# Mixer stage: GpSimd's key work starts later and in smaller pieces, and small steps of VectorE and ScalarE change places

### What is the reference?

```python
x = x + 0.5 * swiglu(rmsnorm(x, norm_ffn1[l]), w_ffn1_in[l], w_ffn1_out[l])
h = rmsnorm(x, norm_mix[l])
qa, ka, va, qb_, kb, vb, qc, kc, vc, gate_logits = jnp.split(h @ w_in[l], split_points, axis=-1)
y_a = mixer_a(...)   # 8 heads: q and k are normed, turned by axial_rope, then softmax(q k^T) v
y_b = mixer_b(...)   # 8 heads: windowed softmax with a bias and a sink
y_c = mixer_c(...)   # 4 heads, two softmaxes each: attn = p[..., 0] - lam * p[..., 1]; o = rmsnorm(attn v)
branches = jnp.einsum('bsnw,nwd->bsnd', ys, w_branch[l])
merged = jnp.sum(sigmoid(gate_logits) * branches, axis=2)
x = x + merged @ w_out[l]
x = x + 0.5 * swiglu(rmsnorm(x, norm_ffn2[l]), w_ffn2_in[l], w_ffn2_out[l])

# A's queries and keys: rmsnorm and rotation, here done as (v * turn0 + w * turn1) * (1 / root of the mean square)
q = axial_rope(rmsnorm(q, qg), rope)
k = axial_rope(rmsnorm(k, kg), rope)
```

### Which lines change?

- `column_units` results are copied out of PSUM by ScalarE ahead of half i + 7 rather than i + 6.
- VectorE weighs a branch half ahead of the half named in a table; only the entry 42 moves, from 46 to 47.
- In the second phases of C and of B (ph 1 and 5), the last remainder of `maxima` is made between the two halves of the heads rather than behind both.
- `mean_keys` goes ahead of `maxima(1)`, `scale_values` ahead of `maxima(2)`.
- GpSimd waits for the third `probs_normed` (the first pair of heads divided in C's second phase) before it begins the products, and does the addition and the scaling in four pieces each.

```diff
+        weighed_ahead_of = {36: 32, 38: 34, 44: 40, 47: 42, 56: 52, 58: 54}
...
-                    if i - 6 in column_units:
-                        evacuate(i - 6)
+                    if i - 7 in column_units:
+                        evacuate(i - 7)
...
-                    if i - 4 in branch_units:
-                        weigh(i - 4)
+                    if i in weighed_ahead_of:
+                        weigh(weighed_ahead_of[i])
...
-                for half in halves_of[branch]:
+                for n, half in enumerate(halves_of[branch]):
+                    if n == 1 and ph in (1, 5):
+                        to(at_scores[ph] + 4)
...
             norm_probs(0)
             outputs(0)
+            mean_keys()
             maxima(1)
-            mean_keys()
             norm_probs(1)
             to(at_probs[1] + 2)
             invert_keys()
             outputs(1)
             norm_values()
+            scale_values()
             maxima(2)
-            scale_values()
             norm_probs(2)
...
             wait(pool, self.gated, 4)
+            wait(pool, self.probs_normed, 3)
             for n, h in ((0, slice(0, 8)), (1, slice(8, 10))):
...
             pool.wait_ge(self.ge.sem, self.ge.count)
-            then(pool.tensor_tensor(v, v, w, ALU.add))
+            fives = [(t, slice(h, h + 5)) for t in range(TT) for h in (0, 5)]
+            for t, h in fives:
+                pool.tensor_tensor(v[:, t, h, :], v[:, t, h, :], w[:, t, h, :], ALU.add).then_inc(*self.ge.up())
+            pool.wait_ge(self.ge.sem, self.ge.count)
             wait(pool, self.inverted, 1)
-            pool.tensor_tensor(v, v, bc(a_ri.rearrange("p (t h) -> p t h", t=TT), HD), ALU.mult).then_inc(*self.keys_normed.up())
+            for t, h in fives:
+                last = pool.tensor_tensor(v[:, t, h, :], v[:, t, h, :], bc(a_ri[:, 10 * t + h.start:10 * t + h.stop], HD), ALU.mult)
+            last.then_inc(*self.keys_normed.up())
```

### Where does the old version spend its time?

One profiled execution on the slowest core, in us unless ns is written; L12 is line 12 of the kernel. 1 busy time (PEld: TensorE's weight loads), 2 busy tenths in 40 slices (PEclk: granted clock), 3 DMA queues, 4 the chain that ended last, 5 costly groups with the idle time before them and its releaser, 6 DMA issues.

```text
span 2899.1 us, 55899 instructions
## 1 busy us (share of the span) xinstructions
PE 2644.0 (91%) x23862; PEld 1748.5 (60%) x23862; DVE 1399.3 (48%) x2042; ACT 981.5 (34%) x1705; POOL 188.1 (6%) x195
## 2 busy tenths in 40 slices
PE   8999999999999999999999989899999989766676
PEld 6877777878877778875433333344788865332332
DVE  6776767877867767543110001424777763000001
ACT  4435655444446645431100100212455542000000
POOL 0102000000002000000000000002243310000000
PEclk9999999999999999999999999999899999987877
DMA  8764345766763348544899999713000017999998
GB/s 306 276 256 174 121 146 224 297 261 252 300 230 137 139 165 308 215 150 167 352 422 420 422 421 421 304 66 115 17 17 11 11 45 286 421 421 421 421 420 337
DMA packets 103994, 716.95 MB, mean 247 GB/s; under 512 B 11948, under 2 KB 14380, under 8 KB 19800
## 3 DMA queue, kind: packets, MB, share of 16 engines
q1 hardware_dynamic: 93016, 663.75, 57.9%
q10 hardware_dynamic: 10752, 49.81, 4.5%
HBM read 711.65 MB, written 1.86 MB: 246 GB/s over the span
## 4 chain that ended last, share of the span: by engine, by line
PE 62%; DMA 20%; DVE 12%; ACT 3%; issue 2%; SPq 0%; ACTq 0%; DVEq 0%
DMA weight_ring<-in_stream 20%; PE banks L2168 9%; PE banks L668 6%; PE banks L670 6%; PE banks L669 6%; PE banks L1109 3%; PE banks L1998 3%; PE banks L1111 3%; PE banks L1110 3%; PE banks L2533 3%; PE banks L2577 2%; PE banks L2973 1%; PE banks L2059 1%; DVE split_high L1486 1%; DVE split_high L665 1%
## 5 line engine op out<-in xcount | busy, mean ns | idle before, releaser
L2168 PE MATMUL banks<-weight_ring,scratch 128*32 128x256 f32 (+1 forms) x4256 | 557.3, 505 | 147.0 <-DMA weight_ring<-in_stream 145.5
L2168 PEld LDWEIGHTS banks<-weight_ring,scratch 128*32 128x32 f32 (+1 forms) x4256 | 184.0, 129 | 500.4 <-DMA weight_ring<-in_stream 256.6
L665 DVE TENSOR_TENSOR split_high<-weight_ring,split_high 128x1024 fp32r<-128x1024 f32 x198 | 242.8, 1238 | 124.1 <-ACT split_high L660 121.9
L660 ACT CAST split_high<-weight_ring 128x1024 fp32r<-128x1024 f32 x198 | 206.8, 1052 | 273.3 <-PE banks L670 198.5
L2319 DVE TENSOR_TENSOR scratch<-scratch,banks 128x512 f32<-128x512 f32 (+1 forms) x32 | 17.7, 555 | 558.8 <-PE banks L2168 558.8
L1486 DVE TENSOR_TENSOR split_high<-weight_ring,split_high 128x1024 fp32r<-128x1024 f32 x128 | 161.3, 1271 | 115.6 <-ACT split_high L1368 115.5
L668 PE MATMUL banks<-split_high,features_low 128*128 128x512 f32 x480 | 189.9, 396 | 0.2 <-DVE resid L701 0.2
L670 PE MATMUL banks<-split_high,features_high 128*128 128x512 f32 x480 | 187.1, 390 | 0.0
L669 PE MATMUL banks<-split_high,features_high 128*128 128x512 f32 x480 | 186.8, 389 | 0.0
L1368 ACT CAST split_high<-weight_ring 128x1024 fp32r<-128x1024 f32 x128 | 133.5, 1052 | 137.7 <-PE banks L1111 131.9
L2228 ACT ACTIVATE scratch<-banks 128x512 f32<-128x512 f32 (+1 forms) x32 | 15.7, 490 | 469.0 <-PE banks L2168 469.0
(11 more groups left out here) (454 smaller groups left out, 4846.4 us busy)
## 6 DMA issues: line engine op xcount, KB each, us to landing
weight_ring<-in_stream SPq DMA_DIRECT2D x628, 1024.0 KB, 9.8
scratch<-in_kept ACTq DMA_DIRECT2D x24, 1024.0 KB, 8.5
scratch<-in_pair_rows ACTq DMA_DIRECT2D x8, 448.0 KB, 3.6
scratch<-in_kept ACTq DMA_DIRECT2D x6, 512.0 KB, 5.6
scratch<-in_lora ACTq DMA_DIRECT2D x2, 1536.0 KB, 8.9
front<-in_gain_rows ACTq DMA_DIRECT2D x5, 512.0 KB, 4.0
bias<-bias_rows SPq DMA_DIRECT2D x1, 2304.0 KB
scratch<-in_routing ACTq DMA_DIRECT2D x1, 1040.5 KB, 5.0
```

What stands on the lines that cost most here:

```text
L660: act.copy(split[i % 4][0], source(i)).then_inc(*self.rounded.up())
L665: dve.tensor_tensor(lo, source(i), hi.bitcast(F32), ALU.subtract).then_inc(*self.rest.up())
L2168: last = pe.matmul(self.psum[q * M:(q + 1) * M, (GATE, UP, DOWN)[part], 0:W], left, w[j][:, q * W:(q + 1) * W], start=(k == 0), stop=(k == ...
```

### How fast was the old version?

| what | value |
|---|---|
| median of 3 runs | 2899.9 us |
| the profiled execution's own time | 2901.04 us |
| its span | 2899.1 us |
| TensorE busy in the span | 2644.0 us (91%) |
| VectorE, ScalarE, GpSimd busy | 1399.3, 981.5, 188.1 us |
| TensorE waiting for a remainder (L1486) ahead of the products of L1109, both layers | 11.0 us, 10 times |
| first layer, 280 to 300 us: TensorE busy, granted clock | 16.52 of 20 us, 0.94 |
| first layer, 300 to 380 us: TensorE busy | 79.86 of 80 us |
| first layer, 380 to 400 us: TensorE busy, granted clock | 17.12 of 20 us, 0.91 |
| one 128x512 product (L1109 to L1111) in those stretches | 0.39 us, and 0.63 us for some time after a longer wait |

### What was expected?

TensorE was taken to bound the kernel in a mixer; each layer loses about 5.3 us at the keys and gains 4.3 near 390 us, 2 to 3 us lost in both layers: 2902.5 us, 8 in 10 between 2895 and 2910.

### Faster or slower?

The edit hardly moved the run time (+0.28%).

With the change the kernel takes 2908.3 us (median of 11 runs, 2902.71 to 2911.41) against 2899.98 us for the kernel before (11 runs, 2894.03 to 2904.56). The ratio is 1.0028, 95% interval 1.0019 to 1.0037: slower by 0.28%, about 8 us. The profiled execution took 2907.54 us, its span is 2905.6 us (2899.1 before).

The account below looks back on a forecast made before the run.

Parts of the forecast that it names:

- the forecast's own slow case: A's keys: VectorE and GpSimd hold each other up more, keys come near 312 us, the time is 2909 us.
- GpSimd would start near 291 us, have 16.7 us of work and 1 to 2 us more because VectorE works beside it, and the keys would be ready near 309 to 310.: GpSimd's key work: begins near 291 us, 16.7 us plus 1 to 2, so keys ready near 309 to 310.
- the 1 to 2 us of company: GpSimd's key work: about 1 to 2 us longer because VectorE's remainders run beside it.
- TensorE would come to the transposes near 301 us instead of 305.92.: Keys' transposes: GpSimd idle near 284 us, earlier mean and remainder let TensorE arrive near 301 us, not 305.92.
- Near 390 us a remainder no longer made behind a weighing would give 4.3 us a layer.: Near 390 us: waits of 2.43 and 0.45 us and slow products after them go, about 4.3 us.
- A layer would lose 5.3 us at the keys, the second like the first.: Keys' transposes: start 3.5 us later, low clock behind costs about 1.6 us; about 5.3 us lost per layer.
- the forecast of 1 us a layer: Whole layer: 5.3 us lost at the keys, 4.3 gained near 390 us, about 1 us lost.

Follow-up runs that it names:

- late part alone: Kernel before, plus only A's second-half weighing moved from half 46 to 47 and the remainder between the maxima's halves in B's second phase: 2896.94 us, ratio 0.9973.

### Why was the prediction right in its direction and short in its size?

The main cause: the new wait makes GpSimd begin A's key work at 290.1 us instead of 272.4, with 20 us of work ahead, so the keys are ready at 310.2 us in the first layer, while TensorE stands at their transposes from 300.1 on. The change without this one wait took 2886.83 us, where the kernel before took 2905.17 on the same chip; the wait alone, put into the kernel before, made it 17 us slower. Everything else in the change, taken together, gains.

The forecast was 2902.5 us, 2.6 above the kernel before; measured were 8.3 above. Its range (2895 to 2910 us) held the time by 1.7 us, and the time is over 0.2% slower, which had been given 0.27, not within 0.2%, which had been given 0.59. The outcome is close to the forecast's own slow case: VectorE and GpSimd hold each other up more, the keys come near 312, the time is 2909 us.

- *GpSimd would start near 291 us, have 16.7 us of work and 1 to 2 us more because VectorE works beside it, and the keys would be ready near 309 to 310.* The start was right, the work was mis-sized: it took 20.1 us. TensorE stood 10.1 us in both layers, where the forecast's own moments make 8 to 9. The keys' 310.2 us looks right by luck: the profiled execution was 0.9 us ahead of the one before already when the first mixer began, so counted from the mixer's first transposes as in that execution GpSimd began at 291.0 and ended at 311.1.
- *The same step, the 1 to 2 us of company.* GpSimd's first sixteen products took 10.49 us, against 7.04 before and 6.11 where GpSimd starts early in the changed kernel. Read one by one, five of the sixteen took 1.23 to 1.44 us, all the others 0.24 to 0.73. Each of the five ran beside a VectorE instruction with two inputs in SBUF (four remainders and one multiplication) and ended 0.1 to 0.3 us behind it. Before, two products were held like that, and one in the changed kernel without the wait. So a hold cost a product about 1 us, and the new start put three more of them into GpSimd's path. This is read from the traces; the remainders were not moved away by a run.

Timeline of the changed kernel, first layer: a remainder, the product held beside it, and a product of the same shape with no remainder beside it:

```profile
291.05 1.47 DVE L1487 TENSOR_TENSOR split_high<-weight_ring,split_high 128x1024 fp32r<-128x1024 f32 x1
291.40 1.44 POOL L1672 TENSOR_TENSOR scratch<-scratch,small 128x128 f32<-128x128 f32 x1
294.20 0.45 POOL L1672 TENSOR_TENSOR scratch<-scratch,small 128x128 f32<-128x128 f32 x1
```

The Trainium skill, in "SBUF — State Buffer", section "Who interferes with whom", says that a GpSimd instruction that reads SBUF and a VectorE instruction with two inputs in SBUF, or in a mode of two ports, as scalar steps can be, exclude each other for a whole instruction. These rows agree for two inputs. The trace of before agrees for a scalar step: VectorE's four-element one (the last step of a maximum), begun at 284.28 us, ended at 286.90, and GpSimd's addition ended at 286.88.

- *TensorE would come to the transposes near 301 us instead of 305.92.* Right: 300.1, or 301.0 without those 0.9 us. The forecast credited this to GpSimd keeping out of VectorE's way, to the mean moved ahead and to the remainder made earlier. The first of the three was not needed: with GpSimd started early, but its addition in four pieces, the four-element step took 0.55 us (2.62 before, 0.17 with the wait) and TensorE came at 299.5.
- *Near 390 us a remainder no longer made behind a weighing would give 4.3 us a layer.* Nearly right: 3.9 and 3.8 us in the traces; this late part alone, put into the kernel before, made it 8 us faster.
- *A layer would lose 5.3 us at the keys, the second like the first.* This term was mis-sized. It was added up from transposes 3.5 us later and 1.6 us of low clock behind them (which make 5.1, not 5.3). In the first layer, counted from the mixer's first transposes (those of branch C), the keys' transposes started 5.2 us later, since GpSimd's work was longer. The low clock cost 1.4, and 0.8 came back behind it (sixteen later transposes took 1.91 us instead of 2.57): 5.8 us. In the second layer these are 6.8, 2.3 and 0.8: 8.3 us. The forecast worked from the first layer, whose trace before held slow products near 298 us (0.63 us each) ahead of the keys, so there a drop of the clock went when a new one came. In the second layer of that profile, after nearly the same short waits, the products kept their 0.39 to 0.40 us, so there was nothing to win back.

Timeline of TensorE in the kernel before, second layer, and below it in the changed one behind the keys' wait:

```profile
917.60 0.50 PE L1109 MATMUL banks<-split_high,features_low 128*128 128x512 f32 x1 [0.48 <-DVE split_high L1486]
917.94 0.40 PE L1110 MATMUL banks<-split_high,features_high 128*128 128x512 f32 x1
918.18 0.40 PE L1111 MATMUL banks<-split_high,features_high 128*128 128x512 f32 x1
```

```profile
932.83 2.40 PE L1237 MATMUL banks<-ident,scratch 128*128 128x128 f32 x10 [10.09 <-POOL scratch L1689]
934.87 0.78 PE L1110 MATMUL banks<-split_high,features_low 128*128 128x512 f32 x1
935.45 0.63 PE L1111 MATMUL banks<-split_high,features_high 128*128 128x512 f32 x1
```

With 0.5 us more at the keys in the first layer, 3.0 more in the second, and 0.9 us less given back late, the forecast of 1 us a layer becomes the 6.4 us that the two traces show. The medians of the runs differ by 8.3 us; the profiled executions by 6.5. What the remaining 2 us are was not traced; they lie within the scatter of single runs (2902.71 to 2911.41 us).

What stays open: how the 10 us that lie between the late part alone (2896.94 us) and the change without the wait (2886.83) divide among the pieces, the earlier mean, the earlier remainder in C's second phase, and the two smaller moves (ScalarE's copies one half later, the scaling of C's outputs ahead of the next maxima). They were not run apart. The traces place the gain ahead of the scores of branch B, which come behind A's keys: there the kernel without the wait is 5.6 us ahead of the kernel before in the first layer and 3.9 in the second.

### What carries over to other kernels?

Before giving an engine a later start, add up all that it still has to do and compare the sum with the moment its result is wanted: here 20 us of work began 10 us before TensorE stood waiting. Price the company of another engine instruction by instruction, by what will run beside it at the new place: here five products were held about 1 us each, two at the old place. If a long instruction of GpSimd holds up VectorE, cutting it into pieces shortens that hold to what is left of one piece (0.55 us for the four-element step, not 2.62). Where nothing ran beside them the pieces cost 0.8 us for both instructions; beside VectorE's remainders the addition took 4.45 us and the scaling 4.73, against 2.96 and 2.33 undivided, and there TensorE still waited only 0.41 us for the keys. Delaying the whole chain takes the hold away too, and can put GpSimd on the critical path. And a wait that goes may take a slow stretch of the clock with it, or not: read that in every repetition of the stage, not in the first alone.

### What did the runs show of the hardware that was not expected?

The clock after short waits isn't the same from layer to layer. In the kernel before, the products behind C's divisions ran slow in the first layer (0.63 us each, from 297.88) and not in the second (0.39 to 0.40). With the late part alone, which leaves the stage as it was up to there, they ran slow in both layers. The row is from the second layer of that kernel:

```profile
914.65 0.63 PE L1110 MATMUL banks<-split_high,features_low 128*128 128x512 f32 x1
```

So about 1.5 us (what the second layer of that kernel lost there against the kernel before) can come or go with the same instructions and nearly the same waits. Behind a wait of 10 us the clock was low in both layers and in both kernels that had such a wait. The Trainium skill, in "TensorE: Matmul & The Clock Gate", section "HAM oscillation — how this bites in real kernels", describes products that start at a lowered clock behind each wait for data; the transposes that took 2.40 us behind the 10 us wait, against 1.31 us behind one of 0.41, agree.

VectorE and GpSimd held each other up one instruction at a time, in both directions. GpSimd's products of 0.25 to 0.46 us lasted 1.23 to 1.44 us beside VectorE's remainders and a multiplication, and ended 0.1 to 0.3 us behind them. Short GpSimd instructions held VectorE as well: of its four scalings of 128x256, which took 1.14 us together in the other kernels and 3.44 us where GpSimd's products of v ran beside them, two lasted 1.46 and 1.37 us, and the products of v beside these took 1.30 and 1.33 us.
